# Down product of 64 experts as three single-pass products, with shorter row lists, in a fused gMLP, mLSTM and mixture-of-experts layer

## Chip, cores and metric

The kernel runs on one core of a Trainium2 chip. The metric is the time of one execution on the device in microseconds; the time before is 1397.58 us, the median of 3 runs (1396.43 to 1400.85).

## What is computed

One encoder layer over 512 positions of width 1024, in float32. A projection feeds a gMLP branch and an mLSTM branch; they are merged, and a layer norm gives x1. Then come the experts, which the change is about, an embedding gate, a shared expert and a second layer norm. Cut to what matters here:

```
scores = sigmoid(xb @ w_router)            # 64 experts, 8 chosen per position, in 4 of 8 groups
combine = weights of the chosen 8, normalised, times 2.5
hg = einsum('td,edf->tef', xb, w_gate_e)   # 1024 -> 256 for each expert
hu = einsum('td,edf->tef', xb, w_up_e)
hid = silu(hg) * hu * combine[..., None]
routed = einsum('tef,efd->td', hid, w_down_e)   # 256 -> 1024
x = layer_norm(ALPHA * x1 + routed + shared + gate * embedding)
```

## The kernel before

The experts run one after the other, 64 in all, each on a list of up to 128 positions that chose it. (A second pass for experts with more positions exists behind a branch and is not taken.) Each engine has its own program with explicit semaphore waits; nothing is planned at build time, so the order of the code is the order of the work. `experts_in_order` (L70) writes out experts 0 to 2 and 63 and runs the 60 between them in a loop of six per turn.

Numbers are split for TensorE. A float32 matmul takes two records of two passes each. A number rounded to the single-pass form (float32r, suffix _h) and the remainder (suffix _l) give nearly the same result from three single-pass products, high x high, high x low and low x high (`product`, L1604 to L1606). Before the change gate and up products are done in this way and the down product is a plain float32 matmul.

For expert u the engines do this:

- SyncE (L519 to L549) loads gate and up weights into one of three buffers `gu` (1 MB each, L493) and down weights into one of three buffers `dn` (1 MB, L497). The load of gate and up for expert e waits for the gate and up product of expert e - 3 (`next_gu`), that of the down weights for the down product of e - 3 (`next_dn`).
- GpSimd (L685 to L711) gathers the rows of x1 for expert u + 2 by the indices `ixg` and scatters the output rows of u - 1 to `y_rows` by the indices `ixs`, both as indirect DMAs, one after the other.
- ScalarE (L970 to L1008) rounds gate and up weights of u + 1 (`high`, two halves, L980), applies silu, rounds the transposed rows (`xgt_hi`, L967), copies the output rows of u - 1 out of PSUM (`rows_out`, L986) and copies the transposed hidden rows of u (L1000).
- VectorE (L1416 to L1499) works out the list of u + 2 from six sums of a one-hot product (`list_of`, six small operations, and `rows_of`), builds a one-hot mask (L1413), subtracts to get the rest of gate and up of u + 1 (`low`, L1472), multiplies gate, up and weight (L1492) and subtracts for the rows' rest (`xgt_lo`, L1438). Before `rows_of` overwrites an index buffer it waits for scattered rows, in one of six turns for newer ones than it needs.
- TensorE (L1876 to L1920) does 24 products for gate and up of u, transposes the gathered rows of u + 1 (L1866), makes the list of u + 3 (L1858), multiplies the down weights of u - 1 (L1895) and transposes the hidden rows of u (L1918).

Ahead of the loop ScalarE's order is `xgt_hi(T0 + 1)` and then `high(0, 0, 0)`; VectorE's is `xgt_lo(T0 + 1)`, `low(0, 0)` and the sum of the embedding (`add_embedding(0)`, L1452), for whose end ScalarE waits before it rounds the weights of expert 1. After the loop the rest of the layer follows (`hi_split`, L736, `lo_tail`, L1518, `whole`), which starts on ScalarE once the last output rows are out.

## Time and profile before

| | |
|---|---|
| median of 3 runs | 1397.58 us |
| profiled execution | 1394.2 us, of which span 1392.5 us |
| TensorE matmul | 1299.5 us busy, 93% |
| VectorE | 821.1 us busy, 59% |
| ScalarE | 632.6 us busy, 45% |
| experts' stage | about 609 to 1285 us |

The rows further below come from one execution. A row of a timeline or chain begins with its start in microseconds from the span's start, then its duration. Square brackets give the idle time of the engine ahead of it and what ended that. Matmuls overlap, so the distance between their starts counts, not the duration; the chain of waits gives that distance.

### The profile page before, as it was taken

The page shows a single profiled execution, that of the slowest core. Times are in us where ns is not written, and L with a number is a line of the kernel's source. Part 1 is how long each engine was busy: PE and PEld are TensorE (multiplying, and loading weights), DVE is VectorE, ACT ScalarE, POOL GpSimd, SP SyncE. Part 2 cuts the span into 40 slices and gives each one's busy share as a digit, 9 for nine tenths or more (in the row PEclk, how much of TensorE's full clock was granted, in tenths as well). Part 3 has the DMA queues.
Part 4 walks back from the last instruction along what each step waited for, and adds up shares of the span by engine and source line. Part 5 has one row for each costly group of instructions (what it writes and reads, how often), then busy time and mean ns, then how long its engine had stood idle before and what let it go on. Part 6 is the DMA issues. An engine that isn't in the chain of part 4 may idle for free.

```text
span 1392.5 us, 17035 instructions
## 1 busy us (share of the span) xinstructions
PE 1299.5 (93%) x5805; PEld 990.2 (71%) x5805; DVE 821.1 (59%) x1285; ACT 632.6 (45%) x655; POOL 193.9 (14%) x196
## 2 busy tenths in 40 slices
PE   6999999999999999869999999999999999998970
PEld 5887778778788887757776777766776676675760
DVE  4324454433343466676777677677677677664498
ACT  4321341531334224145565666655665665564221
POOL 2000002000000004121121211211211211221100
PEclk9999999999999999889999999999999999999986
DMA  7221211113332423838999999999999999994961
GB/s 243 91 91 61 90 61 61 61 60 108 105 106 95 170 91 121 323 110 318 361 367 360 355 353 361 344 346 353 349 341 342 348 334 352 355 356 146 372 248 60
DMA packets 82408, 319.17 MB, mean 229 GB/s; under 512 B 16232, under 2 KB 19904, under 8 KB 57408
## 3 DMA queue, kind: packets, MB, share of 16 engines
q1 hardware_dynamic: 57728, 273.69, 53.7%
q0 software_dynamic: 18784, 33.63, 6.5%
q10 hardware_dynamic: 5856, 11.34, 2.3%
q8 instruction: 22, 0.36, 0.1%
q14 instruction: 18, 0.15, 0.0%
HBM read 314.40 MB, written 38.80 MB: 254 GB/s over the span
## 4 chain that ended last, share of the span: by engine, by line
PE 72%; DVE 10%; DMA 10%; ACT 4%; issue 3%; ACTq 1%; SPq 0%; DVEq 0%; POOL 0%; POOLq 0%
PE ps L1604 18%; PE ps L1606 17%; PE ps L1605 17%; PE aux L1895 11%; DMA gu<-in_w_up_e 9%; PE ps L1866 3%; DVE yt L1530 2%; ACT gu_h L980 2%; DMA xg<-x_rows,ixg 1%; DVE gu_l L1472 1%; DVE state L1154 1%; PE aux L1918 1%; PE aux L1684 1%; DVE xgT_l L1438 1%; DMA x_in<-in_x 1%
## 5 line engine op out<-in xcount | busy, mean ns | idle before, releaser
L1472 DVE TENSOR_TENSOR gu_l<-gu,gu_h 128x2048 fp32r<-128x2048 f32 x128 | 288.2, 2292 | 169.1 <-ACT gu_h L980 169.1
L980 ACT ACTIVATE gu_h<-gu 128x2048 fp32r<-128x2048 f32 x128 | 238.1, 1912 | 45.5 <-DMA gu<-in_w_up_e 40.3
L1895 PE MATMUL aux<-dn,hidT 128*128 128x512 f32 x512 | 235.4, 602 | 1.2 <-ACT hidT L1000 1.2
L1604 PE MATMUL ps<-gu_h,xgT_h 128*128 128x512 f32 x512 | 206.9, 404 | 11.3 <-DVE gu_l L1472 5.4
L1050 DVE TENSOR_TENSOR w_l<-raw,w_h 128x2048 fp32r<-128x2048 f32 x41 | 94.0, 2292 | 187.9 <-ACT w_h L736 187.8
L1606 PE MATMUL ps<-gu_h,xgT_l 128*128 128x512 f32 x512 | 201.6, 394 | 0.0
L1605 PE MATMUL ps<-gu_l,xgT_h 128*128 128x512 f32 x512 | 200.8, 392 | 0.0
L736 ACT ACTIVATE w_h<-raw 128x2048 fp32r<-128x2048 f32 x48 | 91.9, 1916 | 181.9 <-PE ps L1606 174.3
L1895 PEld LDWEIGHTS aux<-dn,hidT 128*128 128x128 f32 x512 | 92.1, 190 | 93.2 <-issue 91.8
L986 ACT ACTIVATE y_sb<-aux 128x1024 f32<-128x1024 f32 x64 | 65.7, 1026 | 169.4 <-PE aux L1895 169.4
L699 POOL DMA_INDIRECT y_rows<-y_sb,ixs x64 | 65.1, 1017 | 511.5 <-ACT y_sb L986 381.3
L1604 PEld LDWEIGHTS ps<-gu_h,xgT_h 128*128 128x128 f32 x512 | 97.2, 190 | 33.9 <-issue 15.4
L1606 PEld LDWEIGHTS ps<-gu_h,xgT_l 128*128 128x128 f32 x512 | 96.7, 189 | 20.9
L1605 PEld LDWEIGHTS ps<-gu_l,xgT_h 128*128 128x128 f32 x512 | 97.2, 190 | 18.6
L1604 PE MATMUL ps<-xT_h,w_h 128*128 128x512 f32 x256 | 100.7, 393 | 1.0 <-DVE w_l L1050 1.0
L1605 PE MATMUL ps<-xT_l,w_h 128*128 128x512 f32 x256 | 100.1, 391 | 0.0
L1606 PE MATMUL ps<-xT_h,w_l 128*128 128x512 f32 x256 | 100.0, 391 | 0.0
L1438 DVE TENSOR_TENSOR xgT_l<-ps,xgT_h 128x1024 fp32r<-128x1024 f32 x65 | 78.9, 1213 | 4.3 <-ACT xgT_h L967 4.3
L967 ACT ACTIVATE xgT_h<-ps 128x1024 fp32r<-128x1024 f32 x65 | 66.6, 1025 | 26.7 <-PE ps L1866 26.5
L686 POOL DMA_INDIRECT xg<-x_rows,ixg x66 | 69.1, 1047 | 59.4 <-issue 30.5
L1604 PE MATMUL ps<-w_h,xT_h 128*128 128x512 f32 x192 | 75.8, 395 | 0.0
L1605 PE MATMUL ps<-w_l,xT_h 128*128 128x512 f32 x192 | 75.4, 393 | 0.0
(322 smaller groups left out, 1979.7 us busy)
## 6 DMA issues: line engine op xcount, KB each, us to landing
gu<-in_w_gate_e SPq DMA_DIRECT2D x64, 1024.0 KB, 7.1
gu<-in_w_up_e SPq DMA_DIRECT2D x64, 1024.0 KB, 16.2
dn<-in_w_down_e SPq DMA_DIRECT2D x64, 1024.0 KB, 15.5
raw<-in_w_in SPq DMA_DIRECT2D x28, 1024.0 KB, 5.0
yt<-y_rows SPq DMA_DIRECT2D x3, 4096.0 KB, 15.4
raw<-in_w_pa SPq DMA_DIRECT2D x4, 1024.0 KB, 5.2
raw<-in_w_pb SPq DMA_DIRECT2D x4, 1024.0 KB, 4.9
raw<-in_w_out SPq DMA_DIRECT2D x4, 1024.0 KB, 4.9
```

The costliest lines, as they stand in the source:

```text
L686: pool.indirect_dma_start(xg[n][:, :], None, x1_rows, bass.IndirectOffsetOnAxis(ixg[q][:, 0:1], 0), bounds_check=last_token, oob_is_err=Fa ...
L736: nc.scalar.activation(w_h[s][:, :, :], raw[s][:, :, :], ACT.Copy).then_inc(hi_ready, 1)
L967: nc.scalar.activation(xgT_h[:, :, :], ps[:, 0:2, :].rearrange("p b (k s) -> p (b k) s", k=HK), ACT.Copy).then_inc(xgt_high, 1)
L980: nc.scalar.activation(gu_h[s % 2][:, :, at, :], gu[s % 3][:, :, at, :], ACT.Copy).then_inc(gu_high, 1)
L986: nc.scalar.activation(y_sb[s % 2][:, :], aux[:, 2:4, :].rearrange("p c n -> p (c n)"), ACT.Copy).then_inc(y_ready_x, 1)
L1050: TT(w_l[s][:, :, :], raw[s][:, :, :], w_h[s][:, :, :].bitcast(F32), ALU.subtract).then_inc(lo_ready, 1)
L1438: TT(xgT_l[:, :, :], ps[:, 0:2, :].rearrange("p b (k s) -> p (b k) s", k=HK), xgT_h[:, :, :].bitcast(F32), ALU.subtract).then_inc(xgt_low, 1)
L1472: TT(gu_l[s % 3][:, :, at, :], gu[s % 3][:, :, at, :], gu_h[s % 2][:, :, at, :].bitcast(F32), ALU.subtract).then_inc(gu_low, 1)
L1604: mm(bank, a_h, b_h, start=first, stop=False)
L1605: mm(bank, a_h, b_l, start=False, stop=False)
L1606: return mm(bank, a_l, b_h, start=False, stop=last)
L1895: ins = mm(aux[:, 2 + c, :], hidT[:, k, :], dn[s % 3][:, k, c * W:(c + 1) * W], start=(k == 0), stop=(k == 1))
```

## The change

The transposed hidden rows and the down weights are each split into a rounded part and a rest, and the down product becomes 12 single-pass matmuls of 512 columns. ScalarE rounds the hidden rows and all down weights of expert u - 1 (`hidden_high`) between the two halves of gate and up of u + 1; VectorE subtracts (`hidden_low`) between its two halves. Output rows of u - 2, not u - 1, are copied there, ahead of `hidden_high`. To make room there are two buffers of down weights, whose rest is written in place, and one of the rounded part; the load of down weights for e waits for the down product of e - 2, and in SyncE's order it follows gate and up of e + 2. The product of silu and up is written over `sg`.

The one-hot product now gives nine sums, three for each of gather index, scatter index and weight, so one reduction and one addition make a list. VectorE waits for the scatter of exactly four experts before. Its program has nine experts written out ahead of the loop and not three. Ahead of the loop ScalarE rounds the weights of expert 0 before the gathered rows; VectorE's order is kept there.

```diff
@@ -67,12 +67,12 @@
         eng.wait_ge(s, value)
 
 
-def experts_in_order(eng, expert):
-
-
-    for u in range(3):
+def experts_in_order(eng, expert, apart=0):
+
+
+    for u in range(3 + 6 * apart):
         expert(u, u, 0)
-    with eng.Fori(0, (NEXP - 4) // 6) as i:
+    with eng.Fori(apart, (NEXP - 4) // 6) as i:
         for s in range(3, 9):
             expert(6 * i + s, s, i)
     expert(NEXP - 1, NEXP - 1, 0)
...
@@ -230,27 +230,29 @@
         wsum = small2("wsum", [P, NT])
         in_tile = small2("in_tile", [P, 1])
         tile_no = small2("tile_no", [P, NT])
+        tile_row = small2("tile_row", [P, NT])
+        row_in_tile = small2("row_in_tile", [P, 1])
         cmax = small2("cmax", [P, 1])
         spot2[0] = at_y
         y_sb = [small2(f"y_sb{n}", [P, D]) for n in range(2)]
         pT_h = sb("pT_h", [P, 2, SEQ], F32R, at_y + 4 * KB)
         pT_l = small2("pT_l", [P, 2, SEQ], F32R)
         spot2[0] = max(spot2[0], at_y + 8 * KB)
-        sg = small2("sg", [P, DE])
-        hid = small2("hid", [P, DE])
-        hidT = small2("hidT", [P, 2, P])
-        ixg = [small2(f"ixg{n}", [P, 1], U32) for n in range(6)]
-        ixs = [small2(f"ixs{n}", [P, 1], U32) for n in range(6)]
-        cw = [small2(f"cw{n}", [P, 1]) for n in range(6)]
-        list_parts = small2("list_parts", [P, NLIST])
-        list_token = small2("list_token", [P, 1])
-        list_row = small2("list_row", [P, 1])
-        list_weight = small2("list_weight", [P, 1])
+        sg = sb("sg", [P, DE], F32, at_ws)
+        hidT_h = sb("hidT_h", [P, 2, P], F32R, at_ws + KB)
+        hidT_l = small2("hidT_l", [P, 2, P], F32R)
+        list_index = small2("list_index", [P, 6, 2], U32)
+        list_sum = small2("list_sum", [P, 6, 3])
+        ixg = [list_index[:, n, 0:1] for n in range(6)]
+        ixs = [list_index[:, n, 1:2] for n in range(6)]
+        cw = [list_sum[:, n, 2:3] for n in range(6)]
         stat2 = small2("stat2", [P, NT, 2, 6])
         mv2 = small2("mv2", [P, NT, 2])
         rstd2 = small2("rstd2", [P, NT])
         off2 = small2("off2", [P, NT])
-        dn = [sb(f"dn{b}", [P, 2, D], F32, at) for b, at in enumerate((0, 8 * KB, spot2[0]))]
+        dn = [sb(f"dn{b}", [P, 2, D], F32, 8 * KB * b) for b in range(2)]
+        dn_l = [sb(f"dn_l{b}", [P, 2, D], F32R, 8 * KB * b) for b in range(2)]
+        dn_h = sb("dn_h", [P, 2, D], F32R, spot2[0])
         wr_parts = sb("wr_parts", [P, NK, 2, NEXP], F32R, spot2[0])
         logits = sb("logits", [P, NT, NEXP], F32, spot2[0] + 4 * KB)
         spot2[0] += 8 * KB
...
@@ -531,21 +535,21 @@
                 if first:
                     sp.wait_ge(slice_done, S + 12)
                 gu_load(2, 2)
-                dn_load(2, 2)
 
                 def next_gu(e, s):
                     wait_in_loop(gu_done, ps_no * NEXP + e - 2)
                     gu_load(e, s % 3)
 
                 def next_dn(e, s):
-                    wait_in_loop(dn_done, ps_no * NEXP + e - 2)
-                    dn_load(e, s % 3)
+                    wait_in_loop(dn_done, ps_no * NEXP + e - 1)
+                    dn_load(e, s % 2)
 
                 next_gu(3, 3)
                 with sp.Fori(0, (NEXP - 4) // 6) as i:
                     for s in range(4, 10):
                         next_gu(6 * i + s, s)
-                        next_dn(6 * i + s - 1, s - 1)
+                        next_dn(6 * i + s - 2, s - 2)
+                next_dn(NEXP - 2, NEXP - 2)
                 next_dn(NEXP - 1, NEXP - 1)
 
                 wait_in_loop(gu_done, (ps_no + 1) * NEXP - 2)
...
@@ -970,14 +975,23 @@
             def experts_of_pass(ps_no, first=False):
                 T0, E0, S0 = ps_no * (NEXP + 1), ps_no * NEXP, ps_no * (16 * NEXP // 2)
 
-                def high(e, s, i):
-
-                    act.wait_ge(gu_landed[s % 3], ps_no * (32 * turns(s % 3, 3)) + 32 * (among(s, i, 3) + 1))
-                    if s >= 2:
-                        act.wait_ge(gu_done, E0 + e - 1)
-                    for n in range(2):
-                        at = slice(n * HK, (n + 1) * HK)
-                        nc.scalar.activation(gu_h[s % 2][:, :, at, :], gu[s % 3][:, :, at, :], ACT.Copy).then_inc(gu_high, 1)
+                def high(e, s, i, n):
+
+                    if n == 0:
+                        act.wait_ge(gu_landed[s % 3], ps_no * (32 * turns(s % 3, 3)) + 32 * (among(s, i, 3) + 1))
+                        if s >= 2:
+                            act.wait_ge(gu_done, E0 + e - 1)
+                    at = slice(n * HK, (n + 1) * HK)
+                    nc.scalar.activation(gu_h[s % 2][:, :, at, :], gu[s % 3][:, :, at, :], ACT.Copy).then_inc(gu_high, 1)
+
+                def hidden_high(v, s, i):
+
+                    act.wait_ge(hidt_done, E0 + v + 1)
+                    nc.scalar.activation(hidT_h[:, :, :], aux[:, 0, 0:2 * P].rearrange("p (k s) -> p k s", k=2),
+                                         ACT.Copy).then_inc(hidt_ready, 1)
+                    act.wait_ge(dn_landed[s % 2], ps_no * (16 * turns(s % 2, 2)) + 16 * (among(s, i, 2) + 1))
+                    wait_any(act, dn_done, E0 + v)
+                    nc.scalar.activation(dn_h[:, :, :], dn[s % 2][:, :, :], ACT.Copy).then_inc(dn_high, 1)
 
                 def rows_out(v, s, i):
 
...
@@ -990,21 +1004,25 @@
                     if s == 0 and first:
                         act.wait_ge(wp_added, NT)
                     if s < NEXP - 1:
-                        high(u + 1, s + 1, i)
+                        high(u + 1, s + 1, i, 0)
+                    if s >= 2:
+                        rows_out(u - 2, s - 2, i)
+                    if s:
+                        hidden_high(u - 1, s - 1, i)
+                    if s < NEXP - 1:
+                        high(u + 1, s + 1, i, 1)
                     act.wait_ge(gu_done, E0 + u + 1)
                     nc.scalar.activation(sg[:, :], ps[:, 2, 0:DE], ACT.Silu).then_inc(silu_ready, 1)
                     xgt_hi(T0 + u + 2)
-                    if s:
-                        rows_out(u - 1, s - 1, i)
-                    act.wait_ge(hidt_done, E0 + u + 1)
-                    nc.scalar.activation(hidT[:, :, :], aux[:, 0, 0:2 * P].rearrange("p (k s) -> p k s", k=2),
-                                         ACT.Copy).then_inc(hidt_ready, 1)
 
                 if first:
                     act.wait_ge(slice_done, S + 16)
+                for n in range(2):
+                    high(0, 0, 0, n)
                 xgt_hi(T0 + 1)
-                high(0, 0, 0)
                 experts_in_order(act, expert)
+                rows_out(NEXP - 2, NEXP - 2, 0)
+                hidden_high(NEXP - 1, NEXP - 1, 0)
                 rows_out(NEXP - 1, NEXP - 1, 0)
 
             experts_of_pass(0, first=True)
...
@@ -1331,14 +1349,15 @@
                     dve.wait_ge(x1h_ready, 2 * t + n + 1)
                     part = (slice(None), slice(n * HK, (n + 1) * HK), slice(t * P, (t + 1) * P))
                     TT(x1T_l[part], tiles((2 * t + n) % 4), x1T_h[part].bitcast(F32), ALU.subtract).then_inc(x1l_ready, 1)
-            dve.wait_ge(route_const, 5)
+            dve.wait_ge(route_const, 7)
+            for n, column in enumerate((tile_no, in_tile, None, tile_row, row_in_tile)):
+                if column is not None:
+                    step.inc(nc.vector.tensor_copy(table[:, :, :, n], column[:, :].unsqueeze(2).to_broadcast([P, NT, NU])))
 
             dve.wait_ge(router_done, NT)
             nc.vector.tensor_reduce(logits[:, :, :], ps[:, 0, :].rearrange("p (t n e) -> p t e n", t=NT, n=2),
                                     AX.X, ALU.add).then_inc(logits_ready, 1)
 
-            step.inc(nc.vector.tensor_copy(table[:, :, :, 0], in_tile[:, :].unsqueeze(2).to_broadcast([P, NT, NU])))
-            step.inc(nc.vector.tensor_copy(table[:, :, :, 1], tile_no[:, :].unsqueeze(2).to_broadcast([P, NT, NU])))
             full = [P, NT, NEXP]
             dve.wait_ge(scores_ready, 1)
             sel = sel8[:, :, :, :].rearrange("p t g e -> p t (g e)")
...
@@ -1415,23 +1434,12 @@
 
             def list_of(q, count):
                 dve.wait_ge(list_done, count)
-                wait_any(dve, rows_listed, count - 1)
-                at = 8 * (q % 2)
-                nc.vector.tensor_copy(list_parts[:, :], aux[:, 1, at:at + NLIST]).then_inc(list_step, 1)
-                part = [list_parts[:, n:n + 1] for n in range(NLIST)]
-                dve.wait_ge(list_step, 4 * count - 3)
-
-                STT(list_token[:, :], part[1], float(P), part[0], ALU.mult, ALU.add).then_inc(list_step, 1)
-                TT(list_weight[:, :], part[3], part[4], ALU.add).then_inc(list_step, 1)
-                dve.wait_ge(list_step, 4 * count - 1)
-                STT(list_row[:, :], list_token[:, :], float(TOPK), part[2], ALU.mult, ALU.add).then_inc(list_step, 1)
-                nc.vector.tensor_scalar(ixg[q][:, :], list_token[:, :], float(P * NOWHERE), None, ALU.add)
-                TT(cw[q][:, :], list_weight[:, :], part[5], ALU.add).then_inc(list_ready, 1)
-
-            def rows_of(q, count):
-                dve.wait_ge(list_step, 4 * count)
-                nc.vector.tensor_scalar(ixs[q][:, :], list_row[:, :], float(P * NOWHERE * TOPK - 1), None,
-                                        ALU.add).then_inc(rows_listed, 1)
+                at = 16 * (q % 2)
+                nc.vector.tensor_reduce(list_sum[:, q, :], aux[:, 1, at:at + NLIST].rearrange("p (s c) -> p s c", s=3),
+                                        AX.X, ALU.add).then_inc(list_summed, 1)
+                dve.wait_ge(list_summed, count)
+                nc.vector.tensor_scalar(list_index[:, q, :], list_sum[:, q, 0:2], float(NOWHERE), None,
+                                        ALU.add).then_inc(list_ready, 1)
 
             def xgt_lo(count):
                 dve.wait_ge(xgt_high, count)
...
@@ -1461,42 +1469,52 @@
                         dve.wait_ge(scattered[0], ps_no * (16 * NEXP // 2))
                         dve.wait_ge(scattered[1], ps_no * (16 * NEXP // 2))
                     list_of(n, L0 + n + 1)
-                    rows_of(n, L0 + n + 1)
                     if n == 0:
                         onehot_of(0, 2, L0 + 1)
-                def low(e, s):
-
-                    for n in range(2):
-                        dve.wait_ge(gu_high, 2 * (E0 + e) + n + 1)
-                        at = slice(n * HK, (n + 1) * HK)
-                        TT(gu_l[s % 3][:, :, at, :], gu[s % 3][:, :, at, :], gu_h[s % 2][:, :, at, :].bitcast(F32),
-                           ALU.subtract).then_inc(gu_low, 1)
+                def low(e, s, n):
+
+                    dve.wait_ge(gu_high, 2 * (E0 + e) + n + 1)
+                    at = slice(n * HK, (n + 1) * HK)
+                    TT(gu_l[s % 3][:, :, at, :], gu[s % 3][:, :, at, :], gu_h[s % 2][:, :, at, :].bitcast(F32),
+                       ALU.subtract).then_inc(gu_low, 1)
+
+                def hidden_low(v, s):
+
+                    dve.wait_ge(hidt_ready, E0 + v + 1)
+                    TT(hidT_l[:, :, :], aux[:, 0, 0:2 * P].rearrange("p (k s) -> p k s", k=2), hidT_h[:, :, :].bitcast(F32),
+                       ALU.subtract).then_inc(hidt_low, 1)
+                    dve.wait_ge(dn_high, E0 + v + 1)
+                    TT(dn_l[s % 2][:, :, :], dn[s % 2][:, :, :], dn_h[:, :, :].bitcast(F32), ALU.subtract).then_inc(dn_low, 1)
 
                 if not again:
                     gate_read(0)
                 xgt_lo(T0 + 1)
-                low(0, 0)
+                for n in range(2):
+                    low(0, 0, n)
                 if not again:
                     dve.wait_ge(x1_stored, 16 * NT)
                     add_embedding(0)
                 S0 = ps_no * (16 * NEXP // 2)
 
                 def expert(u, s, i):
+                    if s >= 3:
+                        wait_any(dve, scattered[s % 2], S0 + 16 * (among(s, i, 2) - 1))
                     list_of((s + 2) % 6, L0 + u + 3)
                     if s < NEXP - 1:
                         onehot_of((s + 3) % 2, u + 3, L0 + u + 2)
-                        low(u + 1, s + 1)
+                        low(u + 1, s + 1, 0)
+                    if s:
+                        hidden_low(u - 1, s - 1)
+                    if s < NEXP - 1:
+                        low(u + 1, s + 1, 1)
                     dve.wait_ge(gu_done, E0 + u + 1)
                     dve.wait_ge(silu_ready, E0 + u + 1)
                     dve.wait_ge(list_ready, L0 + u + 1)
-                    STT(hid[:, :], ps[:, 2, DE:2 * DE], cw[s % 6][:, :], sg[:, :], ALU.mult, ALU.mult).then_inc(hid_ready, 1)
+                    STT(sg[:, :], ps[:, 2, DE:2 * DE], cw[s % 6], sg[:, :], ALU.mult, ALU.mult).then_inc(hid_ready, 1)
                     xgt_lo(T0 + u + 2)
 
-                    if s >= 3:
-                        dve.wait_ge(scattered[s % 2], S0 + 16 * (among(s, i, 2) - (s > 3)))
-                    rows_of((s + 2) % 6, L0 + u + 3)
-
-                experts_in_order(dve, expert)
+                experts_in_order(dve, expert, 1)
+                hidden_low(NEXP - 1, NEXP - 1)
 
             def next_slots(ps_no):
                 dve.wait_ge(onehot_ready, ps_no * NU)
...
@@ -1887,13 +1905,14 @@
 
                 def down(v, s, i):
 
-                    pe.wait_ge(hidt_ready, E0 + v + 1)
-                    pe.wait_ge(dn_landed[s % 3], ps_no * (16 * turns(s % 3, 3)) + 16 * (among(s, i, 3) + 1))
+                    pe.wait_ge(hidt_low, E0 + v + 1)
+                    pe.wait_ge(dn_low, E0 + v + 1)
                     wait_any(pe, y_ready_x, E0 + v)
                     for c in range(2):
+                        part = slice(c * W, (c + 1) * W)
                         for k in range(2):
-                            ins = mm(aux[:, 2 + c, :], hidT[:, k, :], dn[s % 3][:, k, c * W:(c + 1) * W], start=(k == 0),
-                                     stop=(k == 1))
+                            ins = product(aux[:, 2 + c, :], ((hidT_h[:, k, :], hidT_l[:, k, :]),
+                                                             (dn_h[:, k, part], dn_l[s % 2][:, k, part])), k, 0, k == 0, k == 1)
                     ins.then_inc(dn_done, 1)
 
                 def expert(u, s, i):
...
```

## Rows read from the trace of the kernel before

**Rows 1.** The chain that ended last, whole span: share of each engine.

```profile
PE 72%; DVE 10%; DMA 10%; ACT 4%; issue 3%; ACTq 1%; SPq 0%; DVEq 0%; POOL 0%; POOLq 0%
```

**Rows 2.** Windows: length, busy us (instructions) of five engines, clock, DMA share, GB/s.

```profile
700.00:800.00 100.00, 100.00 (x452) 71.48 (x451) 71.88 (x120) 61.55 (x60) 19.38 (x20) 1.00 0.96 359
900.00:1000.00 100.00, 98.42 (x434) 70.14 (x433) 68.74 (x113) 60.52 (x57) 20.23 (x20) 1.00 0.94 347
1100.00:1200.00 100.00, 97.70 (x434) 69.83 (x433) 67.24 (x110) 59.64 (x56) 20.12 (x20) 1.00 0.93 344
```

**Rows 3.** Timeline of ScalarE, line L980: start, duration, operation, idle before.

```profile
634.38 3.72 ACT L980 ACTIVATE gu_h<-gu 128x2048 fp32r<-128x2048 f32 x2
...
890.07 3.72 ACT L980 ACTIVATE gu_h<-gu 128x2048 fp32r<-128x2048 f32 x2 [0.20 <-DMA gu<-in_w_up_e]
...
1218.54 3.72 ACT L980 ACTIVATE gu_h<-gu 128x2048 fp32r<-128x2048 f32 x2 [0.20 <-DMA gu<-in_w_up_e]
...
1260.25 3.72 ACT L980 ACTIVATE gu_h<-gu 128x2048 fp32r<-128x2048 f32 x2 [1.10 <-DMA gu<-in_w_up_e]
```

**Rows 4.** Loads of L493, issue to landing: 600 to 620, 740 to 780, 940 to 980.

```profile
DMA to landing us min/median/max: 5.5/6.5/7.6
...
DMA to landing us min/median/max: 7.0/10.0/13.0
...
DMA to landing us min/median/max: 7.0/12.2/17.3
```

**Rows 5.** Chain of waits from 880 to 940 us: start, length, what.

```profile
884.03 0.88 PE ps L1866 x8
...
885.00 3.54 PE aux L1895 x8
...
888.76 0.23 PE ps L1604
...
894.89 16.95 DMA gu<-in_w_up_e
...
911.86 3.30 ACT gu_h L980 x2
...
920.08 0.49 PE ps L1604
```

**Rows 6.** Groups by line: names, shapes, count, busy us, mean ns, idle before.

```profile
L1472 DVE TENSOR_TENSOR gu_l<-gu,gu_h 128x2048 fp32r<-128x2048 f32 x118 | 265.7, 2292 | 158.5 <-ACT gu_h L980 158.5
L980 ACT ACTIVATE gu_h<-gu 128x2048 fp32r<-128x2048 f32 x119 | 221.4, 1912 | 38.5 <-DMA gu<-in_w_up_e 38.5
...
L986 ACT ACTIVATE y_sb<-aux 128x1024 f32<-128x1024 f32 x59 | 60.6, 1026 | 155.3 <-PE aux L1895 155.3
...
L1425 DVE TENSOR_TENSOR list_weight<-list_parts 128x1 f32<-128x1 f32 x60 | 9.2, 153 | 0.0
```

**Rows 7.** Timeline from 600 to 614 us, three engines.

```profile
604.36 3.70 ACT L980 ACTIVATE gu_h<-gu 128x2048 fp32r<-128x2048 f32 x2
...
613.23 3.72 ACT L980 ACTIVATE gu_h<-gu 128x2048 fp32r<-128x2048 f32 x2 [5.17 <-DVE xres L1452]
...
610.71 2.49 DVE L1452 SCALAR_TENSOR_TENSOR xres<-xres,sgp 128x512 f32<-128x512 f32 x4
...
608.74 0.77 PE L1604 MATMUL ps<-gu_h,xgT_h 128*128 128x512 f32 x1 [5.39 <-DVE gu_l L1472]
```

**Rows 8.** Chain of waits from 1230 us to the end.

```profile
1279.29 0.39 ACT hidT L1000
...
1279.72 3.71 PE aux L1895 x8
...
1284.98 1.92 ACT w_h L736
...
1289.27 0.80 PE ps L1604
1290.06 0.43 PE ps L1605
```

33 lines of the change are left out of this document (18 added, 15 removed).

## Prediction

> **What bounds the kernel now.** I began with the chain that ended last, shares by engine [rows 1]: TensorE has 72% of it and DMA 10%. That average hides two stages, so I took windows next [rows 2]. In both, TensorE is 98 to 100% busy at its upper clock level, yet the 16 DMA engines are also 93 to 96% busy, at 344 to 359 GB/s. Two resources this close to full must be told apart by who waits.
>
> The rounding copies of ScalarE tell it, since each begins when gate and up weights are there and the engine is free [rows 3]. From 634.38 to 890.07 us, 25 experts, the period is 255.69 / 25 = 10.23 us, and the copies wait for nothing. From 890.07 to 1218.54 us, 31 experts, it is 328.47 / 31 = 10.60 us, and copies wait for the landing of the up weights. So the first 25 experts run at TensorE's pace and most of the rest at that of the transfers.
>
> The landing times say that the transfers were behind all along [rows 4]: an expert's up weights take 7.6 us on idle queues, 13.0 us around 760 us and 17.3 us around 960 us. They drift later by 9.7 us in about 25 experts, 0.39 us each; 10.23 + 0.39 = 10.62 us is what the transfers need for an expert, which is the period once waiting starts. Three gate-and-up buffers hid this for 25 experts. I read the DMA as a server that is saturated from about 635 us on, with 10.6 us of work per expert for its slowest engine.
>
> The chain around one expert shows the loop [rows 5]: issue at 894.89, landing 16.95 us later at 911.84, rounding by ScalarE, subtraction by VectorE, TensorE starting that expert's products at 920.08, 8.2 us after the landing.
>
> **The change, part by part.** *Down product.* Today 8 records of two passes each take 3.54 us (885.00 in [rows 5]). The new form is 12 matmuls of 512 columns; such a matmul takes 0.23 us in the same chain, so 12 x 0.23 = 2.76 us: 0.78 us less per expert on TensorE. Its own sum falls from 10.23 to about 9.45 us.
>
> *Rounding and rest of the down weights.* ScalarE gets one more 128x2048 copy, 1.91 us, and VectorE one more 128x2048 subtraction, 2.29 us [rows 6], plus a subtraction of 128x256 for the hidden rows, taken as 0.3 us. From the windows, with 100 / 10.23 = 9.8 experts in 100 us, VectorE is busy 71.88 / 9.8 = 7.3 us an expert and ScalarE 61.55 / 9.8 = 6.3 us [rows 2]. New: ScalarE 8.2 us, VectorE 7.3 + 2.3 + 0.3 = 9.9 us, less the short lists.
>
> *Short lists.* Seven small VectorE operations of about 0.15 us [rows 6] become two. They start about 0.1 to 0.2 us apart, so I take 0.5 us off: VectorE 9.4 us. The larger table costs two more broadcasts and two more iotas, which stand beside the wait for the router's products: 0, at worst 1 us if that cover is gone. In the start the list chain is 0.4 us shorter and TensorE waits for it once: -0.4 us.
>
> *Exact wait for scattered rows.* It takes away a wait of VectorE that today falls ahead of idle time of that engine; 0 now. It could cost only if rows scattered four experts ago, over 30 us, had not landed.
>
> So no engine needs more than about 9.7 us per expert with hand-overs. All stay below the 10.6 us of the transfers. The bytes are the same: two gate-and-up loads and one down load per expert, plus gathered and scattered rows, by 359 GB/s x 10.23 us some 3.67 MB. The saving of 0.78 us turns into TensorE's idle time.
>
> *Buffers and order.* The wait between landing and use tightens. In ScalarE's new order after a landing: first half of the gate-and-up copy 1.9, copy of the output rows 1.0 [rows 6], hidden rows 0.4 (1279.29 in [rows 8]), down copy 1.9, second half 1.9. The second half is ready at landing + 7.1. VectorE has done first half, hidden rows and down rest by about 7.5 (2.3 after the down copy's end at 5.2), second half by 9.8, then the gated product and xgT_l, 1.6 more: TensorE starts at +11.9 instead of +8.2. The down load follows gate and up in the queue and lands about 3.5 us behind, so its copy waits up to 0.5 us in addition. The loop of three experts then leaves 3 x 10.6 - 12.2 - 5.6 (24 products) = 14.0 us for issue to landing, where it left 17 before. That is still twice the 7.6 us of idle queues, so a load is always queued and the server stays saturated. Cost per expert 0; it is up to 0.2 us if the thinner queue leaves some DMA engines empty, and a gain is taken up below.
>
> *Start.* ScalarE rounds gate and up of expert 0 before the gathered rows, but VectorE's order still has xgT_l first. Today: xgT_h, then two halves from 604.36, TensorE at 608.74 [rows 7]. New: halves from about 602.9 to 606.6, xgT_h to 607.6, VectorE's xgT_l to 608.9, first half of gu_l to 611.1, TensorE at 611.4: +2.6 us. The embedding sum (610.71) and the copy for expert 1 that waits for it (613.23) move as well. With the 0.4 us of the lists the first loads that wait on TensorE are issued 2.2 us later. Some DMA idleness of the first experts is won back by faster products: I carry +1.5 us (bounds -1 to +2.6).
>
> *Tail.* The last gate-and-up pair lands at 1260.25 [rows 3], and ScalarE's tail split begins at 1284.98, 24.7 us later [rows 8]. New, from the landing: TensorE starts expert 63 at +12.0, ends its 24 products at +17.6 and transposes at +18.5, down product of expert 62 to +21.3, hidden transposes of 63 to +21.8. ScalarE: output rows 62 to +22.3, hidden rows +22.7, down copy +24.6. VectorE: down rest +27.0. Down product of 63: TensorE has been idle for 5.3 us. [...] Output rows +33.5, tail split +34.0. That is 34.0 - 24.7 = +9.3 us; at the upper level 12 x 0.23 would give +6.9. What follows hangs on this split in today's chain and moves with it.
>
> **Sum.** 0 per expert, +1.5 start, +9.3 tail: +10.8 us. The profiled execution took 1394.2 us (span 1392.5 and 1.7 around it), giving 1405.0. The median of the three timed runs is 3.4 us above it, so I predict 1408.4, rounded 1408 us. Own range 1401 to 1419: the tail down to 6.9, start down to -1, and 0.2 x 50 = 10 us upward for a thinner queue.
>
> [...] DMA engines are 96% busy at 359 GB/s [rows 2], which extrapolates to some 374 GB/s when full. [...]
>
> **Rivals.** *A, transfers have headroom, engines set the pace.* For it: TensorE 98% busy even in the waiting stage. Against it: the drift of landings in [rows 4]. Worked out: TensorE and VectorE allow about 9.75 us a period, so 61 experts from 635 us end at 1229.8 instead of 1268.3, -38.5; the tail counted from the last expert's products costs +5.3 (22.0 less 16.7). Sum -33 us: 1365. [...]
>
> *B, deep queueing itself lowers the rate.* The rate fell from 359 to 347 and 344 GB/s as landings went to 17 us [rows 2, 4]. If a queue of 14 us kept the 10.23 us period, 31 experts x 0.37 = 11.5 us would come back: 10.8 - 11.5 = -0.7, 1397. Against it: the drift began while the queue was short.
>
> *C, slower per expert.* This is the slower mechanism of its own: the down copy sits between the two halves on ScalarE, and its load has one buffer less and lands after gate and up. If that landing comes more than 3.5 us behind, everything after it on ScalarE and VectorE is late. The engine loop is VectorE's: 9.4 us busy plus its wait for the down copy. It decides once this wait exceeds 1.2 us. At 0.4 us per expert beyond 10.6, over 55 experts, +22 on top of 10.8: 1430; at half of it 1419.
>
> **Chances.** Forecast 0.62, A 0.11, B 0.13, C 0.14. About 0.3%, 4 us, is what this kernel's measurement can tell from no change. Faster: A and a quarter of B, 0.15. Same: most of B and 0.04 of the forecast, 0.14. Slower: 0.71. The range takes in B and half of C and leaves out A and C's far end: 1393 to 1422.
>
> **What would show it.** Right: the rounding copies about 10.6 us apart, with waits for the up weights from about expert 10 instead of 27; landing near 14 us; DMA share 0.93 or more; TensorE busy under 95% in the loop; gu(0) products at 611; about 34 us from the last landing to the tail split. Wrong: a period under 10.2 with no waits for transfers (A); a rate back at 359 GB/s in the second half (B); VectorE's dn_l waiting for ScalarE's dn_h, that for the down load, by over 1.2 us (C).

## The result and the profile after

The changed kernel takes 1387.01 us (median of 12, 1382.49 to 1389.87); the kernel before takes 1395.62 us in the same comparison (median of 12). The ratio is 0.9939, 95% interval 0.9925 to 0.9953: 0.6% faster. The forecast was 1408 us and slower. The profiled executions stand at spans of 1383.5 and 1392.5 us, 9.0 us apart, and every number of a place below is from these two.

The page after: the chain that ended last by engine, then three groups of the experts' stage (shapes and count, busy us, mean ns, idle before).

```profile
PE 63%; DMA 14%; DVE 12%; ACT 5%; issue 4%; ACTq 1%; POOL 0%; DVEq 0%; SPq 0%; POOLq 0%
...
L1478 DVE TENSOR_TENSOR gu_l<-gu,gu_h 128x2048 fp32r<-128x2048 f32 x128 | 292.4, 2285 | 3.5 <-ACT gu_h L985 3.3
...
L1487 DVE TENSOR_TENSOR dn_l<-dn,dn_h 128x2048 fp32r<-128x2048 f32 x64 | 146.7, 2292 | 38.9 <-ACT dn_h L994 38.1
...
L994 ACT ACTIVATE dn_h<-dn 128x2048 fp32r<-128x2048 f32 x64 | 123.1, 1924 | 28.8 <-DMA dn<-in_w_down_e 28.6
```

TensorE has less of the chain than in [rows 1], DMA and VectorE more. The new copy and subtraction cost what they were priced at, 1.92 and 2.29 us. Each waits a little in most experts, 28.8 / 64 = 0.45 us and 0.6 us.

Windows after (length, busy us of PE, PEld, DVE, ACT, POOL with counts, clock, DMA share, GB/s), to be set beside [rows 2]:

```profile
700.00:800.00 100.00, 97.72 (x501) 80.75 (x500) 93.22 (x91) 81.23 (x70) 42.32 (x21) 1.00 0.95 364
900.00:1000.00 100.00, 95.28 (x488) 78.61 (x486) 91.57 (x88) 79.31 (x69) 33.63 (x20) 1.00 0.93 357
1100.00:1200.00 100.00, 96.37 (x492) 79.55 (x490) 92.01 (x89) 80.58 (x70) 37.40 (x20) 1.00 0.94 365
```

No engine is full and neither are the DMA engines, yet the rate of the last window is 365 GB/s where it was 344. Landing times of gate and up for the same stretches as [rows 4] (600 to 620, 740 to 780, 940 to 980):

```profile
DMA to landing us min/median/max: 6.2/7.2/8.3
...
DMA to landing us min/median/max: 7.3/9.2/12.7
...
DMA to landing us min/median/max: 7.3/9.5/12.8
```

They no longer drift: 12.8 us at 960 where it was 17.3.

**Where the 9 us lie.** The silu copy marks each expert. Its first one starts at 618.27 before and 620.62 after, its last one at 1274.06 and 1259.88, and the tail's split at 1284.98 [rows 8] and 1276.03. Timeline of ScalarE after:

```profile
602.88 3.69 ACT L985 ACTIVATE gu_h<-gu 128x2048 fp32r<-128x2048 f32 x2
606.49 1.00 ACT L972 ACTIVATE xgT_h<-ps 128x1024 fp32r<-128x1024 f32 x1
615.59 3.72 ACT L985 ACTIVATE gu_h<-gu 128x2048 fp32r<-128x2048 f32 x2 [8.10 <-DVE xres L1460]
...
620.62 0.38 ACT L1015 ACTIVATE sg<-ps 128x256 f32<-128x256 f32 x1
...
1259.88 0.38 ACT L1015 ACTIVATE sg<-ps 128x256 f32<-128x256 f32 x1 [2.59 <-PE ps L1624]
...
1264.73 1.91 ACT L994 ACTIVATE dn_h<-dn 128x2048 fp32r<-128x2048 f32 x1
1274.51 1.02 ACT L1000 ACTIVATE y_sb<-aux 128x1024 f32<-128x1024 f32 x1 [7.86 <-PE aux L1624]
...
1276.03 3.71 ACT L741 ACTIVATE w_h<-raw 128x2048 fp32r<-128x2048 f32 x2
```

So the start costs +2.35, the 63 steps between silu copies take 639.26 instead of 655.79 us (-16.5), and the way from the last silu to the split takes 16.15 instead of 10.92 us (+5.2). Start and tail were foreseen; the loop was forecast at no change. Of the 16.5, 4.8 us come from the first 24 periods (mean 10.03 for 10.22), in which the kernel before ran at TensorE's pace, and 11.7 us from the other 39 (10.22 for 10.52). Mean periods over groups of eight experts, from the same copies:

| | from expert 0 | 8 | 16 | 24 | 32 | 40 | 48 | 56 |
|---|---|---|---|---|---|---|---|---|
| before | 10.24 | 10.22 | 10.22 | 10.48 | 10.51 | 10.54 | 10.63 | 10.45 |
| after | 9.93 | 10.09 | 10.05 | 10.31 | 10.21 | 10.16 | 10.17 | 10.25 |

### The profile page after: what moved, and what is told of

Same layout as the page of the kernel before. It is cut to its first block, busy times and chain, and to the rows that moved or that the text cites. A ratio compares the mean times of both kernels' runs of the same rounds, so it can differ in the third digit from the quotient of the medians.

```text
span 1383.5 us, 17276 instructions
## 1 busy us (share of the span) xinstructions
PE 1270.4 (92%) x6061; PEld 1041.1 (75%) x6061; DVE 955.3 (69%) x1085; ACT 751.1 (54%) x719; POOL 310.8 (22%) x198
## 4 chain that ended last, share of the span: by engine, by line
PE 63%; DMA 14%; DVE 12%; ACT 5%; issue 4%; ACTq 1%; POOL 0%; DVEq 0%; SPq 0%; POOLq 0%
PE ps L1622 16%; PE ps L1624 16%; PE ps L1623 16%; DMA dn<-in_w_down_e 11%; PE aux L1622 3%; PE aux L1623 2%; PE aux L1624 2%; DVE yt L1548 2%; PE ps L1884 2%; DVE gu_l L1478 2%; DMA xg<-x_rows,list_index 2%; ACT gu_h L985 2%; ACT dn_h L994 1%; DVE xgT_l L1446 1%; DMA gu<-in_w_up_e 1%
## 5 line engine op out<-in xcount | busy, mean ns | idle before, releaser
L1478 DVE TENSOR_TENSOR gu_l<-gu,gu_h 128x2048 fp32r<-128x2048 f32 x128 | 292.4, 2285 | 3.5 <-ACT gu_h L985 3.3
L985 ACT ACTIVATE gu_h<-gu 128x2048 fp32r<-128x2048 f32 x128 | 244.2, 1910 | 45.4 <-DMA gu<-in_w_up_e 37.1
L1622 PE MATMUL ps<-gu_h,xgT_h 128*128 128x512 f32 x512 | 208.2, 407 | 21.4 <-DVE xgT_l L1446 12.4
L704 POOL DMA_INDIRECT y_rows<-y_sb,list_index x64 | 117.1, 1829 | 385.5 <-ACT y_sb L1000 385.5
L1487 DVE TENSOR_TENSOR dn_l<-dn,dn_h 128x2048 fp32r<-128x2048 f32 x64 | 146.7, 2292 | 38.9 <-ACT dn_h L994 38.1
L691 POOL DMA_INDIRECT xg<-x_rows,list_index x66 | 133.3, 2019 | 59.7 <-issue 31.4
L994 ACT ACTIVATE dn_h<-dn 128x2048 fp32r<-128x2048 f32 x64 | 123.1, 1924 | 28.8 <-DMA dn<-in_w_down_e 28.6
L1622 PE MATMUL aux<-dn_h,hidT_h 128*128 128x512 f32 x256 | 107.1, 418 | 9.7 <-DVE dn_l L1487 7.5
L1623 PE MATMUL aux<-dn_l,hidT_h 128*128 128x512 f32 x256 | 102.2, 399 | 0.0
L1624 PE MATMUL aux<-dn_h,hidT_l 128*128 128x512 f32 x256 | 101.8, 398 | 0.0
```

Of the source, the lines that this page charges most:

```text
L691: pool.indirect_dma_start(xg[n][:, :], None, x1_rows, bass.IndirectOffsetOnAxis(ixg[q], 0), bounds_check=last_token, oob_is_err=False).the ...
L704: pool.indirect_dma_start(y_rows, bass.IndirectOffsetOnAxis(ixs[s % 6], 0), y_sb[s % 2][:, :], None, bounds_check=last_row, oob_is_err=Fal ...
L985: nc.scalar.activation(gu_h[s % 2][:, :, at, :], gu[s % 3][:, :, at, :], ACT.Copy).then_inc(gu_high, 1)
L994: nc.scalar.activation(dn_h[:, :, :], dn[s % 2][:, :, :], ACT.Copy).then_inc(dn_high, 1)
L1478: TT(gu_l[s % 3][:, :, at, :], gu[s % 3][:, :, at, :], gu_h[s % 2][:, :, at, :].bitcast(F32), ALU.subtract).then_inc(gu_low, 1)
L1487: TT(dn_l[s % 2][:, :, :], dn[s % 2][:, :, :], dn_h[:, :, :].bitcast(F32), ALU.subtract).then_inc(dn_low, 1)
```

## The experiments

Fifteen kernels were run. Ratios are against the kernel before on the same chip; "periods" are those of the table's kind. The kernel before had a median of 1393.3 to 1395.6 us in the comparisons, so a difference between kernels of two comparisons is good to about 2 us.

**Is the loop bound by transfers?** First the queue's order, in the kernel before.

```diff
-                        next_gu(6 * i + s, s)
                         next_dn(6 * i + s - 1, s - 1)
+                        next_gu(6 * i + s, s)
```

> The kernel before with one edit: in the loop the down load of an expert is issued ahead of the gate and up load of the next, so that gate and up are asked for about 4.4 us later. Theory D (a load asked for far ahead makes the queue deep, and the deep queue itself carries less: 344 to 347 GB/s at a landing time of 17 us against 359 at 13): the landing time of up weights stays at or below 13 us, the period of an expert stays near 10.2 us to the end, the DMA rate in the second half is 355 GB/s or more, and the time falls by 8 to 12 us. Theory T (the recorded one: transfers need 10.6 us an expert whatever the queue): the copies wait for weights from about the tenth expert on, the period is 10.6 us from there, and the time is the same or up to 8 us longer.

Measured: 1432.61 us, ratio 1.0269 [1.0234, 1.0304]. Neither expectation held. All three loads are now asked for only after the down product, the share falls to 0.88 and the period is 11.0 to 11.1: the edit made the DMA engines idle and tells nothing of deep queues.

Then half of every down load left out, in both kernels (`dn[b][:, 0, :]` alone is loaded; the changed one rounds this half twice and subtracts the rounded part from itself).

> The kernel before, of the down weights in the loop only half loaded (the other half keeps old values), so each expert moves 0.52 MB less. Both D and T expect no wait for weights, a period of 10.2 us to the end and 10 to 12 us less: it gives TensorE's own period without transfers. If a slow second stage stays, neither holds and something else than transfers stretches it.

> The changed kernel, of the down weights in the loop only half loaded (rounding reads the half that is there twice, the rest is taken of the rounded part itself; operations of the same size). If transfers still bind the changed kernel at 10.0 to 10.2 us an expert, the period falls to the engines' 9.6 to 9.8 us and the time by 20 to 35 us. If its loop is bound by VectorE and ScalarE already, the time falls by under 8 us.

Measured: 1385.47 us, ratio 0.9926 [0.9895, 0.9957], and 1349.16 us, ratio 0.9666 [0.9633, 0.9699]. Windows of the first and of the second, and who holds the chain of waits of the second from 900 to 1200 us (L1626 to L1628 are the three products):

```profile
1100.00:1200.00 100.00, 100.00 (x453) 71.47 (x452) 73.47 (x120) 60.99 (x59) 20.02 (x20) 1.00 0.84 310
```

```profile
1100.00:1200.00 100.00, 100.00 (x527) 84.36 (x526) 98.69 (x96) 84.36 (x73) 42.08 (x21) 1.00 0.87 333
...
by line: PE ps L1628 18.9%; PE ps L1626 18.9%; PE ps L1627 18.8%; PE aux L1626 11.0%; PE aux L1627 10.0%; PE aux L1628 10.0%; PE ps L1888 9.3%; PE aux L1941 2.4%; PE aux L1880 0.9%
```

With light transfers the kernel before keeps 10.22 us to the end, TensorE's own pace. The changed one goes at 9.57, and that is TensorE's own pace too: the whole chain is TensorE's, with VectorE 98.7% busy close behind. So the second half of the one and all of the other wait for transfers, worth 9 us (10 to 12 were expected) and 38 us (20 to 35 were).

**Which part of the change moved the transfers?** Two down buffers in the kernel before (`next_dn` waits for e - 2, `dn_load(e, s % 2)`), the lists, exact wait and nine experts apart alone, and the changed kernel with the old lists.

> The kernel before with two buffers of down weights in turn of three; each down load is asked for at the same moment as before, but for the expert one sooner in line. Bytes, order and timing of the queue stay. D and T expect no change, within 3 us. If a buffer less by itself is what cures the second stage, 8 to 12 us less with a period of 10.2 us.

> The kernel before with the short lists, the exact wait and the nine experts of VectorE written out, and nothing of the down product. At stake: the DMA engines of the kernel before need 9.8 to 9.9 us of busy time an expert (share x period), those of the changed one 9.5, and a half down load takes 8.5 against 8.2, at light load as well, so it isn't depth of the queue. Theory L (the layout of the lists or the timing of gathers and scatters that follows from it makes the transfers cheaper): the second stage's period falls to 10.2 to 10.3 us, busy DMA time to 9.6 or less, and the time by 8 to 12 us. Theory P (the cheaper transfers come with the down product or its traffic on ScalarE, VectorE and TensorE): within 3 us of the kernel before, 10.5 to 10.6 us in the second stage, busy DMA time 9.8 or more.

> The changed kernel with the lists of the kernel before (six sums, seven small VectorE operations; the wait for scattered rows stays exact). L: transfers dearer again, busy DMA time 9.8 us an expert, period 10.5 us or more, 15 us or more above the changed kernel. P: VectorE's loop is 0.6 us longer, 9.57 + 0.6 = 10.2 us, so the period is about 10.2 to 10.3 us and the time 1 to 6 us above the changed kernel; busy DMA time stays 9.5 to 9.6 us.

Measured: 1394.35 us, ratio 1.0009 [0.9991, 1.0026]; 1394.53, ratio 0.9994 [0.9979, 1.001]; 1384.02, ratio 0.993 [0.991, 0.9949]. Buffers and lists are worth nothing, and without the short lists the gain is whole, where theory P had expected 1 to 6 us less of it. It belongs to the down product and the order around it.

Next, more VectorE work in the kernel before: three subtractions of 128x256 after `low`, with results that nobody uses.

> The kernel before with three more VectorE subtractions of 128x256 per expert from two SBUF tensors, 1.3 us, whose results nobody reads. GpSimd's indirect DMAs took 1.0 us each in the kernel before and 2.0 us in the changed one, whose VectorE is busy 93% of the time. If VectorE's work from two SBUF operands is what holds up GpSimd's writing of descriptors, some of the indirect DMAs lengthen; if the spread of gathers and scatters is in turn what makes the transfers cheaper, the second stage gets shorter as well (5 us less or more). If it is unrelated, time within 2 us of the kernel before and durations near 1.0 us.

Measured: 1400.6 us, ratio 1.0038 [1.0019, 1.0057]. The period is 10.4 in the middle of the run, and only the last group reaches 10.8. GpSimd's issues stay at 1.0 us, as the second expectation has it, but the time is 6 us above the kernel before, outside both.

**Start and tail mended**, in the changed kernel. ScalarE again rounds the gathered rows of expert 0 ahead of its weights, and the last expert's down weights are loaded into a free area and rounded before its silu copy.

```diff
+                    if s == NEXP - 1:
+                        last_high()
                     act.wait_ge(gu_done, E0 + u + 1)
...
+                xgt_hi(T0 + 1)
                 for n in range(2):
                     high(0, 0, 0, n)
-                xgt_hi(T0 + 1)
...
```

> [...] Expected: 8 to 10 us below the changed kernel, 1377 to 1379 us, if the loop between is bound by transfers through its own pace; if transfers are saturated from the start, the 2.4 us of the start don't come back in full and it is 6 to 8 us.

Measured: 1379.56 us, ratio 0.9894 [0.9875, 0.9914]; 7.5 us below the changed kernel by the medians. From the embedding's copy of ScalarE before the loop (602.35 after, 605.24 here) to the first silu it takes 16.10 us where the changed kernel takes 18.27, from the last silu to the split 9.92 where it took 16.15: 2.2 and 6.2 us. The profiled span shows only 5.5 of these 8.4, since that execution entered the loop 2.9 us later. The 8.4 of the profile lie in the first expectation, the 7.5 of the medians in the second.

**What the slowest of sixteen does.** So far the transfers bind at a mean share of 0.93 to 0.94, with 6 to 7% of the DMA engines' time idle. DMA issues of the window 1100 to 1200 (operation, count, size, median us from issue to landing), kernel before:

```profile
gu<-in_w_gate_e SPq DMA_DIRECT2D x9, 1024.0 KB, 7.0
gu<-in_w_up_e SPq DMA_DIRECT2D x9, 1024.0 KB, 17.2
dn<-in_w_down_e SPq DMA_DIRECT2D x9, 1024.0 KB, 16.6
```

Gate and up are issued 0.4 us apart, 1 MB each, and 3 MB pass in a period of 10.5 us; yet one lands 10 us after the other. The two share a semaphore, which gets sixteen increments for each load (704 for the 44 loads into the first buffer); I read them as one from each of the 16 DMA engines. By that reading the first sixteen of 32 come early, from engines that are already done with both loads, and the last ones come from engines far behind. The trace keeps these increments. For the down loads, which share a semaphore with no other load in flight, the medians between 900 and 1240 us are:

| down loads, after their first increment | 12th | 15th | 16th |
|---|---|---|---|
| before | 1.7 us | 8.1 us | 10.5 us |
| after | 2.7 | 4.8 | 6.3 |
| before, half down load | 1.0 | 2.0 | 2.6 |

In one load of the kernel before thirteen of them come at 1114.92 to 1115.67 us and three at 1117.71, 1121.84 and 1125.10. With a mean share of 0.93 that says, by the same reading: most engines wait for work at times while a few are always behind, and a load lands with the last of them. What makes the difference may be the gathered and scattered rows, a guess to be tested: an expert's list of about 64 rows always fills the first partitions. The next two kernels place the rows of odd experts from partition 127 down.

```diff
-            for dst, pattern, base, cm in ((slot_no, [[1, P]], 0, 0), (iota8, [[1, 8]], 0, 0),
+            for dst, pattern, base, cm in ((slot_no, [[1, P]], 0, 0), (slot_back, [[-1, P]], P - 1, 0), (iota8, [[1, 8]], 0, 0),
...
-                TT(onehot[n][:, :, :], slot_no[:, :].unsqueeze(1).to_broadcast([P, NT, P]),
+                TT(onehot[n][:, :, :], (slot_back if n else slot_no)[:, :].unsqueeze(1).to_broadcast([P, NT, P]),
...
```

> The kernel before with one thing changed: for odd experts the gathered rows are placed from partition 127 downwards, not from partition 0 upwards. The amount of data is the same. Theory U (uneven transfers): in the kernel before, the sixteen increments of one down load come 12 within 0.9 us and the last four up to 10 us later at 875 to 1255 us, while the mean share is only 0.93 to 0.94. So a few of the sixteen DMA engines are always behind, and a load lands when the slowest has done its part. What differs between the engines are the rows gathered and scattered, which always fill the first partitions. If that is the reason, filling from both ends evens it: the last increments come within 5 us to the end, waits for up weights go, the period stays near 10.22 to the end (before 10.45 to 10.63 from expert 24 on), about 8 to 10 us faster, 1386 to 1388 us. Rival V: the engines fall behind for another reason (the packets of the weights themselves, 351 ns in the mean where most take 309), and the rows' places change nothing: within 2 us of before, periods of 10.5 in the second half.

> The changed kernel with the rows of odd experts placed from partition 127 downwards. Theory U: here the last increments of a load come 5 to 7 us after the first; evened, they come within 3 us, the waits for weights shrink (36 us on up weights and 28 us on down weights in 620 to 1240 us), and the period goes from 10.0 to 10.25 towards what the mean busy time of the engines asks for, 9.5 to 9.9: 10 to 20 us faster than the changed kernel, 1367 to 1377 us. Rival V: nothing changes, 1385 to 1389 us.

Measured: 1383.0 us, ratio 0.9923 [0.9896, 0.9951], and 1353.07 us, ratio 0.9701 [0.9656, 0.9747]. Issues and a window of the first:

```profile
gu<-in_w_gate_e SPq DMA_DIRECT2D x10, 1024.0 KB, 6.9
gu<-in_w_up_e SPq DMA_DIRECT2D x10, 1024.0 KB, 9.8
dn<-in_w_down_e SPq DMA_DIRECT2D x10, 1024.0 KB, 8.7
```

```profile
1100.00:1200.00 100.00, 100.00 (x452) 71.48 (x451) 71.71 (x120) 61.68 (x60) 19.75 (x20) 1.00 0.97 362
```

and of the second:

```profile
gu<-in_w_gate_e SPq DMA_DIRECT2D x11, 1024.0 KB, 7.6
gu<-in_w_up_e SPq DMA_DIRECT2D x11, 1024.0 KB, 10.2
dn<-in_w_down_e SPq DMA_DIRECT2D x10, 1024.0 KB, 9.8
```

```profile
1100.00:1200.00 100.00, 99.44 (x523) 83.19 (x522) 97.41 (x92) 83.08 (x73) 43.25 (x22) 1.00 0.99 385
```

Waits of ScalarE for the up weights from 620 to 1240 us (us in total, times, longest), in the changed kernel and in this one:

```profile
ACT gu_h L985 <- DMA gu<-in_w_up_e: 36.4, 41, 1.7
...
ACT gu_h L986 <- DMA gu<-in_w_up_e: 0.9, 3, 0.3
```

Same bytes, same order, and the lag of the sixteenth increment falls to 2.6 and 3.4 us. The kernel before runs at 10.22 us to the end. The changed one runs at 9.6, near TensorE's own 9.57, and gains 34 us where 10 to 20 were expected, with 385 GB/s where 365 had looked like the limit. The uneven rows are shown to be the cause of the waiting: only their places differ, and in the first of the two kernels the place of one scratch tile.

**Why do the weights cost the changed kernel less engine time?** Its lag is smaller too, with the same rows. Queue q1 carries the weights. Its row over 660 to 1240 us (packets, MB, share of 16 engines), before and after:

```profile
q1 hardware_dynamic: 24035, 175.03, 81.4%
```

```profile
q1 hardware_dynamic: 24668, 179.60, 80.2%
```

Share x 580 us / MB x 3.146 MB gives the mean engine time for one expert's weights: 8.49 us before, 8.15 us after. Most kernels with the plain product have 8.4 to 8.5 (x4 8.46, x5 8.51, x7 8.46, x9 8.41), the changed ones 8.1 to 8.2 (x6 8.19, x8 8.15, x10 8.09). But x1, with the plain product and GpSimd's issues at 1.0 us, has 8.33 at its longer period of 11.0 to 11.1, so the order and the spacing of the loads weigh in as well. In the packet records most packets of 8 KB take 309 ns in both kernels; the means, 352 and 338 ns, differ by the few that take 400 to 1200. Two candidates: GpSimd's indirect issues take 1.9 to 2.0 us in the changed kernel instead of 1.0, or the product itself. The first edit below adds seven subtractions on VectorE, the second leaves the two remainders out of the down product.

```diff
                         onehot_of((s + 3) % 2, u + 3, L0 + u + 2)
...
+                        TT(half(rtmp), bc(ones), bc(slot_no), ALU.subtract)
...
```

```diff
-                            ins = product(aux[:, 2 + c, :], ((hidT_h[:, k, :], hidT_l[:, k, :]),
-                                                             (dn_h[:, k, part], dn_l[s % 2][:, k, part])), k, 0, k == 0, k == 1)
+                            ins = mm(aux[:, 2 + c, :], hidT_h[:, k, :].bitcast(F32), dn_h[:, k, part].bitcast(F32), start=(k == 0), stop=(k == 1))
```

> The kernel before with seven subtractions of two float32 operands in SBUF on VectorE, about 2.1 us an expert, right after the one-hot mask, that is in the time in which GpSimd issues the scatter and the gather; their results are not used. VectorE has idle time there. What is still open after the runs with rows from both ends is why the weights' packets take 3 to 4% less engine time an expert in the changed kernel (queue q1 about 8.1 us an expert against 8.4). Theory S: in the changed kernel GpSimd's indirect issues take 1.5 to 2.4 us instead of 1.0 because VectorE is busy beside them, and row packets that come slower disturb the weights less. Then here GpSimd's issues go to 1.5 us or more, queue q1's time falls from 8.4 to about 8.1 us an expert, and the second half goes at 10.2 to 10.3: 5 to 9 us faster than before. Rival R: it has nothing to do with GpSimd: 8.4 us an expert and 10.5 to 10.6 in the second half, within 3 us of before.

> The changed kernel with the down product as four plain float32 matmuls of the rounded parts instead of twelve single-pass ones; all work of ScalarE and VectorE stays, the two remainders are left out of the product. TensorE's own period is then about 10.2 as before. Rival R says that the plain product's reads slow the weights' packets: queue q1 takes 8.4 us an expert, and the loop goes as before in its second half, 10.4 to 10.6, 1395 to 1402 us. Theory S, or any other cause in the order of the work, says that q1 stays at 8.1 us an expert and the period at about 10.2 throughout: 1386 to 1392 us.

Measured: 1402.66 us, ratio 1.0059 [1.0027, 1.0091], and 1400.2 us, ratio 1.004 [1.0019, 1.0062]. In the first GpSimd's gathers went to 2.9 us, its scatters to 1.5, and q1 to 8.37 us an expert, a third of the way; the added VectorE work made the period about 10.5 throughout, so the time misses both expectations. In the second q1 went from 8.15 to 8.36 us, two thirds of the way back. Its time lies in R's range, but 4.7 us of it stand ahead of the first silu copy (625.30 us where the changed kernel has 620.62), and its periods of 10.2 to 10.4 lie between the two expectations:

```profile
q1 hardware_dynamic: 24421, 177.85, 81.5%
```

Neither cause alone is the whole. That the form of the product is part of it stands on this one edit, which also slows TensorE's loop; by what way it reaches the DMA engines stays open. Nor does the lag follow the engine time: with the two kernels at nearly the same 8.4 us, the sixteenth increment of a down load comes 4.0 us after the first in the first of them and 6.2 us in the second, as in the changed kernel. Why its lag is smaller than 10.5 us stays open.

**Rows spread over all partitions.** Row j of a list in partition 8 (j mod 16) + j div 16, in the kernel before and in the changed one with start and tail mended.

```diff
-            for dst, pattern, base, cm in ((slot_no, [[1, P]], 0, 0), (iota8, [[1, 8]], 0, 0),
+            for dst, pattern, base, cm in ((slot_no, [[1, 16], [16, 8]], 0, 0), (iota8, [[1, 8]], 0, 0),
...
```

> The kernel before with row j of every expert's list placed in partition 8 (j mod 16) + j div 16, so that the rows fill every block of eight partitions evenly. [...]

> The changed kernel with start and tail mended and rows spread as in the run before. [...]

Measured: 1385.1 us, ratio 0.9937 [0.9916, 0.9958], with 10.22 us to the end and a lag of 3.5 us; and 1365.56 us, ratio 0.9795 [0.9769, 0.9821], periods 9.66 to 10.09, lag 5.3 us. In the kernel before, this order is worth as much as both ends (1383.0 us, lag 2.6 us) within the about 2 us of two comparisons. In the changed one it helps, against 1379.56 us with start and tail mended alone (x8), but less than both ends do (1345.01 us, x13), and why is not shown. Time and lag follow the places of the rows; which DMA engine serves which partition, no run shows.

**All together**: rows from both ends, start and tail mended.

> The changed kernel with three mendings together: rows of odd experts from partition 127 down, ScalarE's order ahead of the loop put back, and the last expert's down weights rounded early into free buffers. The first alone gave 1353, the other two 7.5 us. They lie in different stretches, so they should add: 1344 to 1348 us. A rival: with the loop bound by VectorE the last down load comes at another time and the tail gives less: 1349 to 1352.

Measured: 1345.01 us, ratio 0.9649 [0.9633, 0.9666], the fastest kernel here: 48.5 us below the kernel before, which took 1393.48 us in that comparison, and 42 us below the changed one. The parts add within 1 us (34 and 7.5). In this run too TensorE is full in the window 900 to 1000 us (100.00 us busy, VectorE 98.69).

## Why the prediction was wrong

- *The step that failed* is "cost per expert 0", that is, the server with "10.6 us of work per expert for its slowest engine", carried over to the changed kernel because "the bytes are the same". The 10.6 was right for the kernel before. It was no property of the bytes: by estimate, share times period, the mean engine had 9.84 us of work (0.935 x 10.52), and the slowest one more because of the uneven rows (x9). After the change the same bytes need 10.2 us. Over 63 periods that made -16.5 us against a forecast of 0. The second halves differ by 0.30 us an expert, 10.52 and 10.22, about as much as queue q1's engine time, 8.49 and 8.15; why that fell is settled only in part (x11, x12), so the cause of the drop itself stays open. By the prediction's own division, the last gate-and-up pair is rounded 18.0 us sooner (1242.28 for 1260.25) where +1.5 was forecast, and the tail behind it costs +9.0 where +9.3 was.
- *What spoke for it and was passed over.* A saturated server is busy all the time, and [rows 2] show the share falling from 0.96 to 0.93 just as the waits begin. In [rows 4] the minimum stays at 7.0 while the maximum goes to 17.3. Both fit engines of which some are early and some late.
- *Signs that came true without the mechanism.* Waits for the up weights from about expert 10: the first is at 692.3 us, expert 8. But the mean periods from there on are 10.05 to 10.31 us and not 10.6. TensorE was busy 95.3 to 97.7% in the three windows, not under 95%.
- *TensorE's own sum* of 9.45 us was 0.12 short: without waits for transfers the changed kernel has 9.57 us, and it is TensorE's (x3). The twelve down matmuls take 2.90 us there (1005.97 to 1008.87 in its chain), not 2.76. VectorE's 9.4 holds: 98.6% of 9.57 is 9.4. The expectations of x6 and x13 call the loop VectorE's; the chain of x3 says otherwise.
- *Landing near 14 us, nothing lost by the thinner queue.* It was 12.4 us for the up weights in the window 1100 to 1200, under two less, and two down buffers alone changed nothing (x4).
- *Start.* +2.6 and -0.4 for the way to the first loads: +2.35 measured, and the order put back returned 2.2 us. But it was carried as +1.5 in the hope of a return, which would have to show in the loop; there it can't be told from the rest.
- *Tail.* 34.0 us from the last landing to the split: the changed kernel rounds expert 63's weights from 1242.28, right after their landing, and splits at 1276.03, 33.75 us. The forecast's +33.5 for the last output rows counts the twelve matmuls of expert 63 as 12 x 0.43 + 0.2 = 5.4 us, from two stretches of the kernel before: after 5.39 and 5.84 us of idle TensorE (608.74, 1289.27) the granted clock was 0.50, and from 1290.06 us on matmuls were 0.43 us apart. It came so: 0.43 us apart at a granted clock of 0.50, after 5.3 us of idle TensorE; in x8, after 1.5 us, they ran 0.23 us apart at 1.00. Chain of waits after:

```profile
1266.68 2.30 DVE dn_l L1487
1269.07 0.77 PE aux L1622
1269.84 0.43 PE aux L1623
1270.26 0.43 PE aux L1624
...
1274.51 0.49 ACT y_sb L1000
...
1276.03 1.92 ACT w_h L741
```

- *Rival A*, 1365 us with engines setting the pace at 9.75 us, described what the kernel does once rows are even (1353 us). With uneven rows the last increments of its loads come late (6.3 us after the first, 3.4 in x10) and keep the kernel from that pace at a mean share of 0.93 to 0.95. *Rival B* had nearly the period, 10.23, and a rate back at 357 to 365 GB/s; its mechanism, the depth of the queue, found no support: x9 has its landings at 9 to 10 us, where before has 17, and still spends 8.4 us of engine time on an expert's weights. *Rival C*'s wait of dn_l for dn_h was 0.6 us, below its point of 1.2.
- *Some 374 GB/s when full*, extrapolated from 359 GB/s at a share of 0.96, is no limit of the changed kernel: with rows from both ends it moves 385 GB/s at 0.99 (x10). The kernel before with such rows stays near it, 362 GB/s at 0.97 (x9).

## What to carry to other kernels

When loads are waited for while the mean share of the DMA engines is below 1, look at how far apart the first and the last increments of a load are, or at two equal loads on one semaphore that "land" far apart; the mean doesn't show it, here 0.93 with a sixteenth increment 10.5 us after the first. With lists of rows that always start at partition 0 this lag was 10.5 us before and 6.3 us after the change, with alternating ends 2.6 and 3.4 us; alternating costs no instruction in the loop and was worth 10 us here before and 34 us after the change. And when two engines are both near 99% busy, the chain of waits tells which of them sets the pace (TensorE in x3, with VectorE at 98.7%). A change that frees an engine shows its worth only when the next limit is moved with it: 0.6% alone here, 3.5% with rows from both ends, start and tail (x13).

## What the runs showed of the hardware

- GpSimd's indirect issues take 1.0 us in the kernel before. In the changed one, with VectorE 92% busy, scatters take 1.9 and gathers 2.0 us; with subtractions of two operands put right beside them (x11) 1.5 and 2.9 us. x7, with VectorE 80 to 82% busy at other moments, stays at 1.0.
- A plain float32 matmul of the down product is two records in the trace (512 on L1895 for 64 experts of four matmuls); the 8 of an expert take 3.54 us, 0.44 each, where a single-pass matmul of 512 columns takes 0.23 us.
- The same 3 MB of weights cost 8.1 to 8.5 us of mean engine time in these kernels. Most of the difference between before and after lies in packets that take 400 to 1200 ns in place of 309, 8.5% of the packets before and 5.6% after.
- With uneven rows the changed kernel moves 357 to 365 GB/s; with the rows of odd experts from the other end the same loads go at 380 to 385 GB/s (x10).
